# Slot values carried in the gather, and a second loop order for items 1 to 9, in a decoder step with a routed channel mixer

## The chip, the cores and the metric

The kernel runs on one core of one Trainium2 chip. The metric is the device time of one execution in microseconds; the runs shown are executions of the same program.

## The reference

The reference is one inference step of a single layer. 256 prompt tokens and 8 sample tokens, each a row of 1024 values, go through a token mixer (causal pooling beside retention) and then a routed channel mixer. All arithmetic is in 32-bit floats. The change lies in the routed mixer, which is, for the normalised and modulated rows `xf`:

```python
logits = xf @ w_router + b_router                       # 32 experts
top_val, top_idx = lax.top_k(logits, 4)
comb = sum(one_hot(top_idx) * softmax(top_val))          # weight of each expert for each row
for e in range(32):
    hh = xf @ w_expert_in[e] + b_expert_in[e]            # 1024 -> 2048
    act = swiglu(hh)                                     # clamped, 2048 -> 1024
    y += comb[:, e] * (act @ w_expert_out[e] + b_expert_out[e])
```

An expert's weights are 2048 x 1024 + 1024 x 1024 values, 12.6 MB. All 32 experts are needed.

## The kernel before

Up to about 510 us the kernel computes the modulation, the token mixer and the router. The rest is the routed mixer, which works in items. An item is up to 32 rows ("slots") that go to one expert; an expert with more than 32 rows has several items, one after the other. With these inputs there are 49 items: experts 0 to 6 have 1, 3, 3, 2, 2, 2 and 2 of them, so expert 1 has items 1 to 3, expert 2 items 4 to 6, expert 3 items 7 and 8, expert 4 items 9 and 10.

The weights of one expert come in six chunks of 2 MB, each into its own buffer `moe_ring[j]`: chunks 0 to 3 are the first layer, 4 and 5 the second. SyncE issues the loads (L497 to L502, called at L520 to L525), expert after expert and chunk after chunk in that order. Ahead of each it waits until the last item of the expert before has used the same chunk:

```python
for e in range(1, E):
    due = sp.value_load(cum_i[0:1, e - 1:e], min_val=1, max_val=ITEMS)
    for j in range(CHUNKS):
        sp.wait_ge(chunk_used[j], due)
        expert(e, j)
```

TensorE raises `chunk_used[j]` behind its last matmul on chunk j of an item, in `hidden` (L969, chunks 0 to 3) and in `outward` (L985, chunks 4 and 5).

For item q, TensorE runs `item(q)` (L1020). `biases` opens the sum of the first layer in bank 0. `hidden(j)` adds chunk j: 16 matmul records with four 32-column groups side by side. Between chunks 0 and 1 `turn_hidden(q - 1)` turns the activated hidden values of the item before. After chunk 1 comes `outward(q - 1)`, the second layer of the item before, and then `gather(q + 1)` (L935), which picks the next item's rows out of `rows` by matmuls with a 0/1 selection `picked`. After chunks 2 and 3, `turn_gathered(q + 1)` turns the gathered rows so that they can be the stationary operand of the next item, and `pick(q + 1)` (L947) uses the same selection on a small table `slot_v` to get the token number and the router's weight of each slot.

VectorE builds the selection (`choose`, L1605), takes the gathered rows and adds the shift (`take_gathered`, L1614), takes token numbers and weights (`take_slots`, L1609), and makes the clamped SwiGLU (`make_act`, L1618) with a sigmoid from ScalarE. ScalarE copies the linear half of the first layer and the turned rows (`squash`, L1231), the turned hidden values, and scales the second layer's output by the slots' weights (`take_outward`, L1245). GpSimd spreads the bias columns and adds the scaled rows to `moe_rows` in HBM by an indirect DMA (`scatter`, L1806); it prepares the next item's bias column when that DMA has landed. The last items are summed on chip.

Of the kernel before, what the change touches and what calls it, by code (L numbers as in the profile page):

```python
# [35 lines left out]
E = 32  # L36
TOPK = 4
LIMIT, ALPHA, EPS = 7.0, 1.702, 1e-6
# [19 lines left out]
SLOTS = 32  # L58
SIDES = P // SLOTS
QUARTER = D // SIDES  # L60
OVERS = 8
ITEMS = E + T * TOPK // SLOTS
SLOT_STEPS = 2
DUES, BASES = 264, 384
ACC = 4
FED_OUT, FED_SAMPLES, FED_ROWS, FED_ALL = (2, 7, 10), (3, 8), 6, 11
BEGIN_AT = 24
SUM_ROWS, SUM_SAMPLES, SUM_ALL = 5, (2, 4, 6), 7
CHUNKS = 6
GAMMA = [float(np.exp(np.log(np.float32(1) - np.float32(2) ** np.float32(-5 - h)))) for h in range(HEADS)]  # L70
# [50 lines left out]
def trunk_kernel(nc, x_prompt, x_sample, c_prompt, c_sample, state_pool, state_ret, w_ada, b_ada, norm1_g, w_in,  # L121
# [7 lines left out]
    with ctx:  # L129
# [9 lines left out]
        def new(name, shape, dt=F32):  # L139
            t = at(name, shape, top[0], dt)  # L140
            top[0] += size(shape, dt)
            return t
# [78 lines left out]
        glu_g = new("glu_g", [2 * SLOTS, COL])  # L221
        glu_l = new("glu_l", [2 * SLOTS, COL])
        glu_s = new("glu_s", [2 * SLOTS, COL])
# [4 lines left out]
        sh_sample = new("sh_sample", [TS, D])  # L228
        lin = at("lin", [2 * SLOTS, COL], h_at)
        assert top[0] <= v_at  # L230
        rows_at = top[0] = v_at
        rows = new("rows", [P, 3, D])
        assert top[0] <= v_at + 12544
        top[0] = v_at + 12544
        over_n = new("over_n", [E, OVERS])
# [7 lines left out]
        item_i = new("item_i", [P, ITEMS + 1], I32)  # L243
# [24 lines left out]
        picked = new("picked", [P, 3, P])  # L268
        bias_sel = new("bias_sel", [96, SLOTS], BF16)
        slot_v = new("slot_v", [P, 3, E, 2])  # L270
# [10 lines left out]
        rstd3 = new("rstd3", [P, 3])  # L281
# [46 lines left out]
        def sem(name):  # L328
            return ctx.enter_context(nc.semaphore(name))
# [45 lines left out]
        rows_ready = sem("rows_ready")  # L375
# [1 line left out]
        counted, items_summed, dues_ready, dues_summed, xg_taken = sem("counted"), sem("items_summed"), sem("dues_ready"), sem("dues_summed"), sem("xg_taken")  # L377
        moe_loaded = [sem(f"moe_loaded{s}") for s in range(CHUNKS)]
        chunk_used = [sem(f"chunk_used{s}") for s in range(CHUNKS)]
        picked_ready, slots_ready, slots_taken = sem("picked_ready"), sem("slots_ready"), sem("slots_taken")  # L380
        bias_sel_ready, xg_ready, xg_turned, xgT_ready = sem("bias_sel_ready"), sem("xg_ready"), sem("xg_turned"), sem("xgT_ready")
        hidden_taken, glu_ready, sig_ready, glu_step, act_ready = sem("hidden_taken"), sem("glu_ready"), sem("sig_ready"), sem("glu_step"), sem("act_ready")
        act_turned, act_taken = sem("act_turned"), sem("act_taken")
# [3 lines left out]
        last_rows_ready = sem("last_rows_ready")  # L387
# [149 lines left out]
        def _(pe):  # L537
# [270 lines left out]
            for j in range(2):  # L808
                a = (ring[2], ring[1])[j]
# [47 lines left out]
            for j in range(2):  # L857
# [5 lines left out]
                for m in range(4):  # L863
                    n = 4 * j + m
# [69 lines left out]

            def gather(q, first=False):  # L935
                pe.wait_ge(picked_ready, 3 * q + 3)
                for t, (t0, n) in enumerate(TILES):
                    if first and t < 2:
                        pe.wait_ge(rows_ready, 2 * t + 2)
                    elif first:  # L940
                        pe.wait_ge(last_rows_ready, 2)
                    for g in range(SIDES):
                        mm = nc.tensor.matmul(side(1, g)[:, 0:QUARTER], picked[0:n, t, 0:SLOTS], rows[0:n, t, g * QUARTER:(g + 1) * QUARTER],  # L943
                                              start=(t == 0), stop=(t == 2))
                mm.then_inc(xg_ready, 1)

            def pick(q, e):  # L947
                pe.wait_ge(picked_ready, 3 * q + 3)
                for t in range(3):
                    values = slot_v[:, t, 0, :] if e is None else slot_v[:, t, bass.ds(e, 1), :].rearrange("p a b -> p (a b)")  # L950
                    mm = nc.tensor.matmul(ps[:, 1, QUARTER:QUARTER + 2], picked[:, t, :], values, start=(t == 0), stop=(t == 2))  # L951
                mm.then_inc(slots_ready, 1)

            def turn_gathered(q):
# [5 lines left out]
            def side(bank, g):  # L960
                return ps[SLOTS * g:SLOTS * (g + 1), bank, :]
# [45 lines left out]
            items_due()  # L1007
            hidden(1, 0)
            pe.wait_ge(routes_ready, 1)
            pick(0, None)  # L1010
            hidden(2, 0)
            prev = pe.value_load(last_i[0:1, 0:1], min_val=E - 2, max_val=ITEMS - 2)
            second = pe.value_load(item_i[0:1, 1:2], min_val=0, max_val=E - 1)
            pe.wait_ge(slots_taken, SLOT_STEPS)
            pick(1, second)
            gather(1)
            hidden(3, 0)
            turn_gathered(1)
# [1 line left out]
            def item(q, kept=False):  # L1020
                before = pe.value_load(item_i[0:1, bass.ds(q - 1, 1)], min_val=0, max_val=E - 1)
                e = pe.value_load(item_i[0:1, bass.ds(q, 1)], min_val=0, max_val=E - 1)
                after = pe.value_load(item_i[0:1, bass.ds(q + 1, 1)], min_val=0, max_val=E - 1)
                biases(q)
                pe.wait_ge(xgT_ready, q + 1)
                hidden(0, e)
                turn_hidden(q - 1)
                hidden(1, e)
                outward(q - 1, before)
                gather(q + 1)  # L1030
                hidden(2, e)
                hidden(3, e)
                if kept:
                    combine(0)
                turn_gathered(q + 1)
                pe.wait_ge(slots_taken, SLOT_STEPS * q + SLOT_STEPS)
                pick(q + 1, after)

            with pe.Fori(1, BEGIN_AT) as q:
                item(q)  # L1040
            sums_begun()
            with pe.Fori(BEGIN_AT, prev) as q:
# [31 lines left out]
        def _(act_e):  # L1074
# [140 lines left out]
            act_e.wait_ge(rstd3_ready, 1)  # L1215
            for t in range(2):
                for h in range(2):
                    nc.scalar.activation(rows[:, t, h * COL:(h + 1) * COL], ps[:, 2 * t + h, :], ACT.Copy, scale=rstd3[:, t:t + 1]).then_inc(rows_ready, 1)
            act_e.wait_ge(state_ready, EARLY_STATES + 1)
            nc.scalar.copy(late_stage[:, 0, :], ps[:, 6, :]).then_inc(state_taken, 1)  # L1220
            act_e.wait_ge(state_ready, EARLY_STATES + 2)
# [6 lines left out]
                act_e.wait_ge(xg_turned, q + 1)  # L1228
                nc.scalar.copy(xgT[:].rearrange("p a s -> p (a s)"), ps[:, 3, 0:2 * P]).then_inc(xgT_ready, 1)

            def squash(q, last=False):  # L1231
                act_e.wait_ge(chunk_used[3], q + 1)
                nc.scalar.copy(lin[:], ps[2 * SLOTS:P, 0, :]).then_inc(lin_ready, 1)  # L1233
                act_e.wait_ge(lin_ready, q + 1)
                act_e.sem_inc(hidden_taken, 1)
                if not last:
                    take_gathered(q + 1)
                act_e.wait_ge(glu_ready, q + 1)
                nc.scalar.activation(glu_s[:], glu_g[:], ACT.Sigmoid, scale=ALPHA).then_inc(sig_ready, 1)

            def take_hidden(q):
                act_e.wait_ge(act_turned, q + 1)
# [19 lines left out]
            act_e.wait_ge(routes_ready, 1)  # L1262
            prev = act_e.value_load(last_i[0:1, 0:1], min_val=E - 2, max_val=ITEMS - 2)
            squash(0)
            with act_e.Fori(1, prev) as q:
                take_hidden(q - 1)
                take_outward(q - 1)
                squash(q)
# [28 lines left out]
        def _(dve):  # L1297
# [270 lines left out]
                ts(picked[:, t, :], const("slot"), rankm[:, t, 0:1], None, ALU.is_equal).then_inc(picked_ready, 1)  # L1568
            for h in range(2):
                cols = slice(h * COL, (h + 1) * COL)  # L1570
                stt(rows[0:TS, 2, cols], ps[0:TS, (7, 4)[h], :], rstd3[0:TS, 2:3], sh_sample[:, cols], ALU.mult, ALU.add).then_inc(last_rows_ready, 1)
            dve.wait_ge(counted, 1)
            step(ts(over_n[:], const("over", E), ps[0:E, 6, 0:1], None, ALU.is_lt))
            step(nc.vector.tensor_reduce(item_n[:], over_n[:], AX, ALU.add))
# [30 lines left out]
            def choose(q, e):  # L1605
                for t in range(3):
                    ts(picked[:, t, :], const("slot"), item_base[:, bass.ds(q, 1)], rankm[:, t, bass.ds(e, 1)], ALU.add, ALU.is_equal).then_inc(picked_ready, 1)  # L1607

            def take_slots(q, at_q):  # L1609
                dve.wait_ge(slots_ready, q + 1)  # L1610
                ts(slots_u[:, at_q], ps[:, 1, QUARTER:QUARTER + 1], const("skip"), None, ALU.add).then_inc(slots_taken, 1)
                cp(slots_w[:, at_q], ps[:, 1, QUARTER + 1:QUARTER + 2]).then_inc(slots_taken, 1)

            def take_gathered(q):  # L1614
                dve.wait_ge(xg_ready, q + 1)
                tt(xg[:], ps[:, 1, 0:QUARTER], sh_q[:], ALU.add).then_inc(xg_taken, 1)  # L1616

            def make_act(q):  # L1618
                dve.wait_ge(chunk_used[3], q + 1)
# [8 lines left out]
                dve.wait_ge(sig_ready, q + 1)  # L1628
                tt(act[:], glu_l[:], glu_s[:], ALU.mult).then_inc(act_ready, 1)

            take_slots(0, slice(0, 1))
            with dve.Fori(0, prev) as q:
                after = dve.value_load(item_i[0:1, bass.ds(q + 1, 1)], min_val=0, max_val=E - 1)
                dve.wait_ge(slots_ready, q + 1)
                choose(q + 1, after)
                take_gathered(q + 1)
                make_act(q)
                take_slots(q + 1, bass.ds(q + 1, 1))

            def spread_slots(q):  # L1640
                step(cp(slot_f[:], slots_u[:, bass.ds(q, 1)]))
# [12 lines left out]
                step(tt(sample_sum[:], sample_sum[:], ps[0:SIDES * TS, 2, QUARTER:2 * QUARTER], ALU.add))  # L1654

            last = dve.value_load(item_i[0:1, bass.ds(prev + 1, 1)], min_val=0, max_val=E - 1)
            dve.wait_ge(slots_ready, prev + 1)
            choose(prev + 1, last)
            step(nc.vector.memset(slot_samples[:], 0.0))
            step(nc.vector.memset(sample_sum[:], 0.0))  # L1660
# [3 lines left out]
            dve.wait_ge(gates_in, 16 * 2 * SIDES)  # L1664
            gate_outward(prev - 1)
            make_act(prev)
            take_slots(prev + 1, bass.ds(prev + 1, 1))
            add_samples(0)
            dve.sem_inc(sum_fed, 1)
            spread_slots(prev)  # L1670
# [202 lines left out]
```

## Time and profile before

| | us |
|---|---|
| median of 3 runs | 1525.83 |
| lowest, highest | 1522.2, 1526.97 |
| profiled execution | 1525.55 |
| its span | 1523.6 |
| PE matmul busy | 1271.9 (83%) |
| DVE busy | 359.4 (24%) |
| ACT busy | 300.9 (20%) |
| POOL busy | 184.3 (12%) |

The chain of work that ended last is put down to PE for 56% of the span and to DMA for 40%. The busy share of an engine is a mean over a span whose stages have different limits. A busy PE is not PE at its peak, since matmuls are pipelined and their ends are modelled.

### The profile page before, as it was taken

What the parts mean: (1) busy time and instruction counts of PE and PEld (TensorE: products, weight loads), DVE (VectorE), ACT (ScalarE), POOL (GpSimd) and SP (SyncE); (2) the same over time, 40 slices, a digit from 0 to 9 for tenths busy, and PEclk for the clock granted to TensorE, in tenths of its full rate; (3) what the DMA queues carried; (4) which work ended last, traced back from release to release, by engine and by line L of the source; (5) the groups of instructions that cost most, each with busy time, mean ns of one, the idle gap of its engine ahead of it and who ended that gap; (6) DMA issues with size and microseconds to landing.
All of it is one profiled execution on the core that took longest, in us unless ns stands there. A gap on an engine that the chain in (4) does not pass through costs nothing.

```text
span 1523.6 us, 27763 instructions
## 1 busy us (share of the span) xinstructions
PE 1271.9 (83%) x11002; PEld 702.5 (46%) x11004; DVE 359.4 (24%) x777; ACT 300.9 (20%) x624; POOL 184.3 (12%) x305
## 2 busy tenths in 40 slices
PE   6999999999999889999964599586968666964596
PEld 2777888776887434443421144232423222321143
DVE  1023114333631422222211122111322112211123
ACT  3000122442100222222211122121212111211112
POOL 0240100110180011111100011000100000000010
PEclk9999999999999899999977799897989878887698
DMA  9876734999546488699999999999999999999994
GB/s 366 306 286 227 263 117 160 394 398 388 182 140 269 152 319 337 273 412 420 410 428 425 427 420 421 424 422 426 421 420 420 429 415 419 409 429 424 426 416 200
DMA packets 77150, 534.80 MB, mean 351 GB/s; under 512 B 6602, under 2 KB 7778, under 8 KB 50257
## 3 DMA queue, kind: packets, MB, share of 16 engines
q1 hardware_dynamic: 67314, 502.91, 80.6%
q0 software_dynamic: 9408, 30.43, 6.0%
q10 hardware_dynamic: 391, 0.93, 0.2%
q8 instruction: 27, 0.44, 0.1%
q14 instruction: 10, 0.08, 0.0%
HBM read 509.04 MB, written 27.69 MB: 352 GB/s over the span
## 4 chain that ended last, share of the span: by engine, by line
PE 56%; DMA 40%; DVE 1%; SPq 1%; issue 1%; ACT 0%; POOL 0%; DVEq 0%; POOLq 0%; ACTq 0%
DMA ring<-in_w_expert_in_dram 22%; PE ps L785 16%; PE ps L974 12%; DMA moe_ring<-in_w_expert_out_dram 10%; PE ps L996 9%; DMA moe_ring<-in_w_expert_in_dram 3%; PE ps L539 2%; PE ps L943 2%; PE ps L827 2%; PE ps L868 2%; PE ps L834 2%; PE ps L814 2%; DMA ring<-in_w_ada_dram 2%; DMA ring<-in_state_ret_dram 1%; DMA sample_rows<-moe_rows 1%; PE ps L586 1%
## 5 line engine op out<-in xcount | busy, mean ns | idle before, releaser
L974 PE MATMUL ps<-ring,xgT 128*32 128x512 f32 x2352 | 322.3, 671 | 173.8 <-DMA ring<-in_w_expert_in_dram 173.2
L785 PE MATMUL ps<-hT,ring 128*128 128x264 f32 x1152 | 267.7, 391 | 3.2 <-ACT hT L1103 2.9
L785 PEld LDWEIGHTS ps<-hT,ring 128*128 128x128 f32 x1152 | 218.4, 192 | 55.2 <-issue 16.8
L974 PEld LDWEIGHTS ps<-ring,xgT 128*32 128x32 f32 x2352 | 66.8, 117 | 314.2 <-DMA ring<-in_w_expert_in_dram 181.1
L996 PE MATMUL ps<-moe_ring,actT 128*32 128x256 f32 x3136 | 181.8, 381 | 3.8 <-DMA moe_ring<-in_w_expert_out_dram 3.7
L1616 DVE TENSOR_TENSOR xg<-ps,sh_q 128x256 f32<-128x256 f32 x48 | 20.4, 425 | 545.4 <-PE ps L943 545.4
L1251 ACT ACTIVATE ostage<-ps,slots_w 32x256 f32<-32x256 f32 x184 | 85.8, 466 | 273.8 <-PE ps L996 272.1
L996 PEld LDWEIGHTS ps<-moe_ring,actT 128*32 128x32 f32 x3136 | 99.4, 111 | 86.0 <-issue 18.1
L974 PE MATMUL ps<-moe_ring,xgT 128*32 128x512 f32 x784 | 94.9, 602 | 26.9 <-DMA moe_ring<-in_w_expert_in_dram 26.9
L943 PE MATMUL ps<-rows,picked 128*32 128x256 f32 (+1 forms) x1176 | 80.1, 386 | 0.3 <-DVE picked L1568 0.3
L1243 ACT COPY actT<-ps 128x256 f32<-128x256 f32 x49 | 18.2, 372 | 310.3 <-PE ps L539 310.3
L1620 DVE TENSOR_SCALAR glu_g<-ps 64x512 f32<-64x512 f32 x49 | 33.4, 682 | 178.0 <-PE ps L974 178.0
L1804 POOL CAST bias_sel<-ct 96x32 bf16 x48 | 10.0, 209 | 532.3 <-PE ps L974 296.1
L1233 ACT COPY lin<-ps 64x512 f32<-64x512 f32 x49 | 28.5, 582 | 190.3 <-PE ps L974 190.3
L974 PEld LDWEIGHTS ps<-moe_ring,xgT 128*32 128x32 f32 x784 | 23.0, 110 | 93.0 <-DMA moe_ring<-in_w_expert_in_dram 49.9
L1813 POOL DMA_INDIRECT moe_rows<-ostage,slot_u x46 | 61.4, 1335 | 32.9 <-issue 32.9
L539 PEld LDWEIGHTS ps<-ct,act 64*128 64x128 f32 x196 | 27.1, 209 | 52.7 <-issue 52.7
L943 PEld LDWEIGHTS ps<-rows,picked 128*32 128x32 f32 (+1 forms) x1176 | 32.7, 108 | 38.0 <-issue 20.0
L1607 DVE TENSOR_SCALAR picked<-ct,item_base,rankm 128x128 f32<-128x128 f32 x144 | 41.2, 343 | 24.7 <-issue 24.7
L1809 POOL COPY slot_u<-slots_u 128x1 uint32 x46 | 8.5, 184 | 282.7 <-ACT ostage L1251 282.7
L1356 DVE COPY projT<-ps 128x264 f32<-128x264 f32 x20 | 8.7, 433 | 131.1 <-PE ps L785 131.0
L951 PEld LDWEIGHTS ps<-slot_v,picked 128*128 128x128 f32 x294 | 37.7, 196 | 2.9 <-issue 2.9
(322 smaller groups left out, 1167.3 us busy)
## 6 DMA issues: line engine op xcount, KB each, us to landing
ring<-in_w_expert_in_dram SPq DMA_DIRECT2D x96, 2048.0 KB, 12.7
moe_ring<-in_w_expert_out_dram SPq DMA_DIRECT2D x64, 2048.0 KB, 12.5
moe_ring<-in_w_expert_in_dram SPq DMA_DIRECT2D x32, 2048.0 KB
ring<-in_w_in_dram SPq DMA_DIRECT2D x18, 2048.0 KB, 12.1
ring<-in_w_ada_dram SPq DMA_DIRECT2D x12, 2048.0 KB, 8.7
ring<-in_state_ret_dram SPq DMA_DIRECT2D x8, 1024.0 KB, 10.5
vslot<-in_state_ret_dram SPq DMA_DIRECT2D x8, 1024.0 KB, 11.5
out_dram<-ring POOLq DMA_DIRECT2D x8, 1024.0 KB, 8.8
```

Source lines behind the costliest of these rows:

```text
L539: return nc.tensor.transpose(out, in_, ident[0:in_.shape[0], 0:in_.shape[0]])
L785: mm = nc.tensor.matmul(ps[:, j, 0:T], ring[s][:, k, j * P:(j + 1) * P], hT[:, k, :], start=(k == 0), stop=(k == KC - 1))
L814: mm = nc.tensor.matmul(ps[:, bank, 0:T], a[:, k, m * P:(m + 1) * P], projT[:, Q0 + k, :], start=(k == 0), stop=(k == KC - 1))
L827: mm = nc.tensor.matmul(ps[:, bank, 0:T], b0[:, k, m * P:(m + 1) * P], projT[:, V0 + k, :], start=(k == 0), stop=False)
L943: mm = nc.tensor.matmul(side(1, g)[:, 0:QUARTER], picked[0:n, t, 0:SLOTS], rows[0:n, t, g * QUARTER:(g + 1) * QUARTER], start=(t == 0), st ...
L951: mm = nc.tensor.matmul(ps[:, 1, QUARTER:QUARTER + 2], picked[:, t, :], values, start=(t == 0), stop=(t == 2))
L974: mm = nc.tensor.matmul(side(0, g), xgT[:, a, j * SLOTS:(j + 1) * SLOTS], w[:, a, g * COL:(g + 1) * COL], start=False, stop=(j == 3 and a ...
L996: mm = nc.tensor.matmul(side(2, g)[:, 0:QUARTER], actT[:, a, h * SLOTS:(h + 1) * SLOTS], w[:, a, g * QUARTER:(g + 1) * QUARTER], start=Fal ...
L1251: mv = nc.scalar.activation(ostage[:, g * QUARTER:(g + 1) * QUARTER], ps[side, 2, 0:QUARTER], ACT.Copy, scale=slots_w[side, bass.ds(q, 1)])
L1607: ts(picked[:, t, :], const("slot"), item_base[:, bass.ds(q, 1)], rankm[:, t, bass.ds(e, 1)], ALU.add, ALU.is_equal).then_inc(picked_ready, 1)
L1620: ts(glu_g[:], ps[0:2 * SLOTS, 0, :], LIMIT, None, ALU.min).then_inc(glu_ready, 1)
L1813: pool.indirect_dma_start(out=moe_rows, out_offset=bass.IndirectOffsetOnAxis(ap=slot_u[0:SLOTS, 0:1], axis=0), in_=ostage[:], in_offset=No ...
```

## The change

`rows` gets two columns more behind each quarter of 256 columns. VectorE's `choose` copies the slot values of the item's expert into them, so that `gather` brings token number and weight along with the rows; `pick` goes, except for item 0, where `first_slots` does it. `take_slots` follows `take_gathered` directly. TensorE's items 1 to 9 run in a loop of their own with another order, and ScalarE's have a loop to match; items from 10 on keep the order of before.

```diff
+DENSE_END = 10
-        rows = new("rows", [P, 3, D])
+        rows = new("rows", [P, 3, SIDES, QUARTER + 2])
 # TensorE
             def gather(q, first=False):
                 pe.wait_ge(picked_ready, 3 * q + 3)
+                if not first:
+                    pe.wait_ge(values_ready, q)
+                    pe.wait_ge(slots_taken, SLOT_STEPS * q)
+                cols = QUARTER if first else QUARTER + 2
...
-                        mm = nc.tensor.matmul(side(1, g)[:, 0:QUARTER], picked[0:n, t, 0:SLOTS], rows[0:n, t, g * QUARTER:(g + 1) * QUARTER],
+                        mm = nc.tensor.matmul(side(1, g)[:, 0:cols], picked[0:n, t, 0:SLOTS], rows[0:n, t, g, 0:cols],
...
-            pick(0, None)
+            first_slots()
             hidden(2, 0)
...
-            pe.wait_ge(slots_taken, SLOT_STEPS)
-            pick(1, second)
             gather(1)
...
             def item(q, kept=False):
...
                 turn_gathered(q + 1)
-                pe.wait_ge(slots_taken, SLOT_STEPS * q + SLOT_STEPS)
-                pick(q + 1, after)
-
-            with pe.Fori(1, BEGIN_AT) as q:
+            def dense_item(q):
...
+                biases(q)
+                pe.wait_ge(xgT_ready, q + 1)
+                hidden(0, e)
+                turn_hidden(q - 1)
+                hidden(1, e)
+                hidden(2, e)
+                hidden(3, e)
+                gather(q + 1)
+                outward(q - 1, before)
+                turn_gathered(q + 1)
+
+            with pe.Fori(1, DENSE_END) as q:
+                dense_item(q)
+            with pe.Fori(DENSE_END, BEGIN_AT) as q:
                 item(q)
 # ScalarE (squash is cut into take_linear, take_gathered, take_sigmoid)
-            with act_e.Fori(1, prev) as q:
+            with act_e.Fori(1, DENSE_END) as q:
+                take_hidden(q - 1)
+                take_linear(q)
+                take_sigmoid(q)
+                take_gathered(q + 1)
+                take_outward(q - 1)
+            with act_e.Fori(DENSE_END, prev) as q:
                 take_hidden(q - 1)
                 take_outward(q - 1)
                 squash(q)
 # VectorE
             def choose(q, e):
                 for t in range(3):
                     ts(picked[:, t, :], ...).then_inc(picked_ready, 1)
+                cp(rows[:, :, :, QUARTER:QUARTER + 2], slot_v[:, :, bass.ds(e, 1), :].broadcast_to([P, 3, SIDES, 2])).then_inc(values_ready, 1)
...
             def take_gathered(q):
                 dve.wait_ge(xg_ready, q + 1)
                 tt(xg[:], ps[:, 1, 0:QUARTER], sh_q[:], ALU.add).then_inc(xg_taken, 1)
+                take_slots(bass.ds(q, 1))
...
             with dve.Fori(0, prev) as q:
                 after = dve.value_load(item_i[0:1, bass.ds(q + 1, 1)], min_val=0, max_val=E - 1)
-                dve.wait_ge(slots_ready, q + 1)
+                dve.wait_ge(xg_ready, q + 1)
                 choose(q + 1, after)
                 take_gathered(q + 1)
                 make_act(q)
-                take_slots(q + 1, bass.ds(q + 1, 1))
```

## Rows read from the trace of the kernel before

**Rows 1.** The page's 40 slices of the span: GB/s that the DMA engines moved.
```profile
GB/s 366 306 286 227 263 117 160 394 398 388 182 140 269 152 319 337 273 412 420 410 428 425 427 420 421 424 422 426 421 420 420 429 415 419 409 429 424 426 416 200
```

**Rows 2.** Stretches: start:end, length; busy per engine; PE clock, DMA share, GB/s.
```profile
564.00:565.00 1.00, 1.00 (x20) 0.49 (x16) 0.00 (x0) 0.00 (x0) 0.00 (x0) 1.00 0.12 49
577.00:578.00 1.00, 1.00 (x13) 0.36 (x16) 0.46 (x2) 0.37 (x1) 0.21 (x1) 1.00 1.38 262
608.00:609.00 1.00, 1.00 (x16) 0.28 (x12) 0.00 (x0) 0.00 (x0) 0.00 (x0) 1.00 0.54 229
622.00:623.00 1.00, 1.00 (x13) 0.39 (x16) 0.37 (x2) 0.37 (x1) 0.21 (x1) 1.00 1.23 229
622.00:1490.00 868.00, 659.13 (x7378) 272.64 (x7378) 166.53 (x438) 159.85 (x335) 80.38 (x173) 0.87 1.01 420
```

**Rows 3.** The chain of waits in order of time: start, length, what it was.
```profile
539.39 16.22 DMA moe_ring<-in_w_expert_in_dram
555.65 3.10 PE ps L974 x16
...
596.89 14.30 DMA moe_ring<-in_w_expert_out_dram
...
672.12 14.51 DMA moe_ring<-in_w_expert_out_dram
```

**Rows 4.** Timeline of SP's issues: start, length, what (x3 is chunks 0 to 2).
```profile
576.55 9.66 SPq L502 DMA_DIRECT2D ring<-in_w_expert_in_dram  x3
...
621.48 9.65 SPq L502 DMA_DIRECT2D ring<-in_w_expert_in_dram  x3
...
651.64 9.79 SPq L502 DMA_DIRECT2D ring<-in_w_expert_in_dram  x3
...
681.91 10.36 SPq L502 DMA_DIRECT2D ring<-in_w_expert_in_dram  x3
```

**Rows 5.** The chain of waits through items 2 and 3, all of it on PE.
```profile
564.67 0.11 PE ps L989 x4
564.78 3.45 PE ps L996 x64
568.24 1.43 PE ps L943 x24
569.66 3.57 PE ps L974 x32
573.23 0.43 PE ps L539 x2
573.67 0.56 PE ps L951 x6
574.23 0.33 PE ps L967 x4
...
574.57 1.92 PE ps L974 x16
576.49 0.62 PE ps L539 x4
...
578.97 0.11 PE ps L989 x4
```

**Rows 6.** Timeline of PE: start, busy, instructions [idle before and what ended it].
```profile
518.51 2.80 PE L943 MATMUL ps<-rows,picked 128*32 128x256 f32 x24 [0.28 <-DVE picked L1568]
...
601.04 1.92 PE L974 MATMUL ps<-moe_ring,xgT 128*32 128x512 f32 x16 [0.93 <-DMA moe_ring<-in_w_expert_in_dram]
```

**Rows 7.** All 192 expert weight loads: issue to landing.
```profile
DMA to landing us min/median/max: 7.6/12.5/26.1
```

**Rows 8.** Timeline of the other engines, in items 3 and 4.
```profile
575.20 0.68 DVE L1629 TENSOR_TENSOR act<-glu_l,glu_s 64x512 f32<-64x512 f32 x1
...
595.38 0.21 POOL L1804 CAST bias_sel<-ct 96x32 bf16 x1 [8.07 <-issue]
```

More of the change, by code:

```diff
@@ L379, in trunk_kernel @@
         chunk_used = [sem(f"chunk_used{s}") for s in range(CHUNKS)]
-        picked_ready, slots_ready, slots_taken = sem("picked_ready"), sem("slots_ready"), sem("slots_taken")
+        picked_ready, values_ready, slots_ready, slots_taken = sem("picked_ready"), sem("values_ready"), sem("slots_ready"), sem("slots_taken")
         bias_sel_ready, xg_ready, xg_turned, xgT_ready = sem("bias_sel_ready"), sem("xg_ready"), sem("xg_turned"), sem("xgT_ready")
@@ L942, in gather, with first_slots @@
                     for g in range(SIDES):
-                        mm = nc.tensor.matmul(side(1, g)[:, 0:QUARTER], picked[0:n, t, 0:SLOTS], rows[0:n, t, g * QUARTER:(g + 1) * QUARTER],
+                        mm = nc.tensor.matmul(side(1, g)[:, 0:cols], picked[0:n, t, 0:SLOTS], rows[0:n, t, g, 0:cols],
                                               start=(t == 0), stop=(t == 2))
                 mm.then_inc(xg_ready, 1)
-            def pick(q, e):
-                pe.wait_ge(picked_ready, 3 * q + 3)
+            def first_slots():
                 for t in range(3):
-                    values = slot_v[:, t, 0, :] if e is None else slot_v[:, t, bass.ds(e, 1), :].rearrange("p a b -> p (a b)")
-                    mm = nc.tensor.matmul(ps[:, 1, QUARTER:QUARTER + 2], picked[:, t, :], values, start=(t == 0), stop=(t == 2))
+                    mm = nc.tensor.matmul(ps[:, 1, QUARTER:QUARTER + 2], picked[:, t, :], slot_v[:, t, 0, :], start=(t == 0), stop=(t == 2))
                 mm.then_inc(slots_ready, 1)
@@ L1009, in _ @@
             pe.wait_ge(routes_ready, 1)
-            pick(0, None)
+            first_slots()
             hidden(2, 0)
             prev = pe.value_load(last_i[0:1, 0:1], min_val=E - 2, max_val=ITEMS - 2)
-            second = pe.value_load(item_i[0:1, 1:2], min_val=0, max_val=E - 1)
-            pe.wait_ge(slots_taken, SLOT_STEPS)
-            pick(1, second)
             gather(1)
@@ L1022, in item @@
                 e = pe.value_load(item_i[0:1, bass.ds(q, 1)], min_val=0, max_val=E - 1)
-                after = pe.value_load(item_i[0:1, bass.ds(q + 1, 1)], min_val=0, max_val=E - 1)
                 biases(q)
@@ L1035, in item @@
                 turn_gathered(q + 1)
-                pe.wait_ge(slots_taken, SLOT_STEPS * q + SLOT_STEPS)
-                pick(q + 1, after)
-            with pe.Fori(1, BEGIN_AT) as q:
+            def dense_item(q):
+                before = pe.value_load(item_i[0:1, bass.ds(q - 1, 1)], min_val=0, max_val=E - 1)
+                e = pe.value_load(item_i[0:1, bass.ds(q, 1)], min_val=0, max_val=E - 1)
+                biases(q)
[11 more added lines that the diff above has]
+            with pe.Fori(DENSE_END, BEGIN_AT) as q:
                 item(q)
@@ L1217, in _ @@
                 for h in range(2):
-                    nc.scalar.activation(rows[:, t, h * COL:(h + 1) * COL], ps[:, 2 * t + h, :], ACT.Copy, scale=rstd3[:, t:t + 1]).then_inc(rows_ready, 1)
+                    nc.scalar.activation(rows[:, t, 2 * h:2 * h + 2, 0:QUARTER], ps[:, 2 * t + h, :].rearrange("p (g n) -> p g n", g=2), ACT.Copy, scale=rstd3[:, t:t + 1]).then_inc(rows_ready, 1)
             act_e.wait_ge(state_ready, EARLY_STATES + 1)
@@ L1229, in take_gathered, with take_linear @@
                 nc.scalar.copy(xgT[:].rearrange("p a s -> p (a s)"), ps[:, 3, 0:2 * P]).then_inc(xgT_ready, 1)
-            def squash(q, last=False):
+            def take_linear(q):
                 act_e.wait_ge(chunk_used[3], q + 1)
@@ L1235, in squash, with take_sigmoid @@
                 act_e.sem_inc(hidden_taken, 1)
+            def take_sigmoid(q):
+                act_e.wait_ge(glu_ready, q + 1)
+                nc.scalar.activation(glu_s[:], glu_g[:], ACT.Sigmoid, scale=ALPHA).then_inc(sig_ready, 1)
+            def squash(q, last=False):
+                take_linear(q)
                 if not last:
                     take_gathered(q + 1)
-                act_e.wait_ge(glu_ready, q + 1)
-                nc.scalar.activation(glu_s[:], glu_g[:], ACT.Sigmoid, scale=ALPHA).then_inc(sig_ready, 1)
+                take_sigmoid(q)
             def take_hidden(q):
@@ L1264, in _ @@
             squash(0)
-            with act_e.Fori(1, prev) as q:
+            with act_e.Fori(1, DENSE_END) as q:
+                take_hidden(q - 1)
+                take_linear(q)
+                take_sigmoid(q)
+                take_gathered(q + 1)
+                take_outward(q - 1)
+            with act_e.Fori(DENSE_END, prev) as q:
                 take_hidden(q - 1)
@@ L1570, in _ @@
                 cols = slice(h * COL, (h + 1) * COL)
-                stt(rows[0:TS, 2, cols], ps[0:TS, (7, 4)[h], :], rstd3[0:TS, 2:3], sh_sample[:, cols], ALU.mult, ALU.add).then_inc(last_rows_ready, 1)
+                stt(rows[0:TS, 2, 2 * h:2 * h + 2, 0:QUARTER], ps[0:TS, (7, 4)[h], :].rearrange("p (g n) -> p g n", g=2), rstd3[0:TS, 2:3],
+                    sh_sample[:, cols].rearrange("p (g n) -> p g n", g=2), ALU.mult, ALU.add).then_inc(last_rows_ready, 1)
             dve.wait_ge(counted, 1)
@@ L1607, in choose, with take_slots @@
                     ts(picked[:, t, :], const("slot"), item_base[:, bass.ds(q, 1)], rankm[:, t, bass.ds(e, 1)], ALU.add, ALU.is_equal).then_inc(picked_ready, 1)
-            def take_slots(q, at_q):
-                dve.wait_ge(slots_ready, q + 1)
+                cp(rows[:, :, :, QUARTER:QUARTER + 2], slot_v[:, :, bass.ds(e, 1), :].broadcast_to([P, 3, SIDES, 2])).then_inc(values_ready, 1)
+            def take_slots(at_q):
                 ts(slots_u[:, at_q], ps[:, 1, QUARTER:QUARTER + 1], const("skip"), None, ALU.add).then_inc(slots_taken, 1)
@@ L1629, in make_act @@
                 tt(act[:], glu_l[:], glu_s[:], ALU.mult).then_inc(act_ready, 1)
-            take_slots(0, slice(0, 1))
+            dve.wait_ge(slots_ready, 1)
+            take_slots(slice(0, 1))
             with dve.Fori(0, prev) as q:
                 after = dve.value_load(item_i[0:1, bass.ds(q + 1, 1)], min_val=0, max_val=E - 1)
-                dve.wait_ge(slots_ready, q + 1)
+                dve.wait_ge(xg_ready, q + 1)
                 choose(q + 1, after)
@@ L1656, in _ @@
             last = dve.value_load(item_i[0:1, bass.ds(prev + 1, 1)], min_val=0, max_val=E - 1)
-            dve.wait_ge(slots_ready, prev + 1)
+            dve.wait_ge(xg_ready, prev + 1)
             choose(prev + 1, last)
@@ L1666, in _ @@
             make_act(prev)
-            take_slots(prev + 1, bass.ds(prev + 1, 1))
             add_samples(0)
```

## The prediction, before the result was known

> **What bounds the kernel now.** I read the slices of the span first, then the stretches by DMA share, then the chain of waits with SP's issues. In the slices the reader is to see that the weight stream runs at about 420 GB/s from the 18th slice on and much slower before [rows 1]. The stretches place the change: from 622 to 1490 us the DMA engines are busy without a break at 420 GB/s [rows 2], so whatever happens earlier, the end is "when the last load of the early items lands, plus the bytes behind it at a fixed rate". Before 622 there are two pauses, read off the 1-us stretches: 564.2 to 577.2 and 608.6 to 622.2, together 26.6 us [rows 2]. They exist because experts 1 and 2 have three items each and PE needs about 14.3 us per item (the second layer of one item begins at 564.67, that of the next at 578.97) [rows 5], 43 us per expert against 30.2 us of loading (c0 of experts 3 and 5 issued at 621.48 and 681.91, half of that) [rows 4]. I write c0 to c5 for an expert's six chunks; c4 and c5 are the second layer. Chunk buffers are single, so a chunk of the next expert is asked for when the last item of this one has used it.
>
> **The change, part by part.** Times of one load, from rows: four chunks into an empty queue take 24.5 us from issue to the landing of the fourth (576.55 to 601.04), two more 10.2 (landing at 611.19) [rows 3, 4, 6]; so a chunk is 5.1 us, plus 4.1 fixed. A chunk alone is then 9.2 us, but the quickest load took 7.6 [rows 7]; for one or two chunks into an empty queue I take 8.4 and 13.5, with the bounds 7.6/12.7 and 9.2/14.3.
>
> *Removed:* the pick matmuls, 0.56 us of PE per item [rows 5]. Nine times in items 1 to 9, 5.0 us; in later items it goes into waiting for loads. Ahead of item 1 the pick and a wait for VectorE go too (under 1 us), but item 1 then waits for c3 of expert 1, which lands at 555.61 as before [rows 3].
>
> *Added at nearly nothing:* two columns more in a gather (256 to 258, 1.43 us becomes 1.44); one VectorE copy of 24 elements a partition per item. The trace has no such copy there; the smallest matching steps are under one `act` step of 0.68 us [rows 8], so 0 to 0.7. It follows the selection for an item that PE gathers only after a second layer or four chunks more, 3.5 us or later, in both loops; without that cover it would cost at most 0.7 x 48 = 34 us, all of it before DMA waits. The slot values are now taken right behind the gather, earlier than before, so the wait that the gather gains is over when it comes. A dense item lets VectorE begin its glu steps only after the gather: five steps of at most 0.68 us [rows 8], 3.4 us, against 3.45 us of second layer and the 2.7 us from there to the turn of `act`. ScalarE's copy of the turned rows now stands after the sigmoid and is exposed behind the biases: I price it 0.1 us an item (0.44 us of copy and semaphores against 0.33 of biases [rows 5]; 0 to 0.4). Behind it in ScalarE's queue waits the scaling of the outputs, then GpSimd's scatter; the scatter holds back the next bias column by 8.07 us [rows 8], which with the steps in front of it I take to fit into an item of 13.8 us; if not, I allow 0.5 us an item, 4.5 in all, inside the range.
>
> *Moved:* the second layer of the preceding item, 0.11 + 3.45 us, and the gather, 1.43 us [rows 5], from between c1 and c2 to behind c3. Where all weights are there this changes nothing. At the first item of an expert (items 1, 4, 7 and 9) it changes the loading. Now the second layer stands in front of c2, so c4 and c5 of the old expert are given back while c2 and c3 of the new one are still arriving: SP asks for them in time, and c4 and c5 land 10.2 us after c3. In the new order PE first has to wait for c3, use it, gather, and only then give back c4 and c5. SP issues in order, so everything behind c4 waits too. And the 5 us of PE work which lay beside the arrival of c3 (item 4 still waited 0.93 us for it [rows 6]) come after it.
>
> The sum, as a ladder. Each c3 comes after a wait of about 3 us, so its 16 matmuls take 3.1 us as they do at 555.65 after such a wait, not 1.8 [rows 3]; c4 is free 1.85 us into the second layer, c5 at 3.56. From the end of the second layer to the end of the next chunk 0: turn 0.43, copy 0.44, chunk 1.8. From one chunk 0 to the end of that item's gather 9.2 us (four chunks of 1.8, turn 0.62, gather 1.45).
> - Expert 1: c3 lands 555.6, used 558.75, gather to 560.2, c4 asked for at 562.05, end of item 1's second layer 563.75. c5 lands 575.55. Item 3 reaches the end of chunk 0 at 580.05 instead of 576.5: c0 of expert 2 is 3.5 us late.
> - Expert 2: c3 580.1 + 24.5 = 604.6, used 607.7, gather 609.15, c4 asked for at 611.05, c5 lands 624.55 (before 611.19). c0 of expert 3 at 629.05 instead of 621.48.
> - Expert 3: c3 653.55, used 656.65, c4 asked for at 660.0, c5 lands 673.5. Items are now two per expert, so c0 to c3 of expert 4 are already queued behind it (asked for from 664) and land until 673.5 + 4 x 5.1 = 693.9.
> - Expert 4: used 697.0, gather 698.45, c4 asked for at 700.35, c5 lands 713.85. Before it landed at 686.63 [rows 3]. From here both kernels keep the queue full (c0 of expert 5 is asked for before c5 of expert 4 has landed: 681.91 now [rows 4], about 705 then).
> So everything behind lands 27.2 us later. No DMA-bound item can give that back, and the end follows the stream. The profiled execution took 1525.55 us for a span of 1523.6, 0.3 us under the median of 1525.83: 1525.55 + 27.2 = 1552.8.
>
> Bounds of the ladder: with c3 at full clock (1.8 us, 1.3 less at four experts) and the quicker landing (0.8 less at the two experts whose c5 is on the path) it is 6.8 less, +20.4. With the slower landing it is 30.2, and with the four gathers as slow as the one at 518.51 after waits, 2.80 us [rows 6], 5.6 more, +35.8.
>
> What the Trainium skill says beside two of these. TensorE: Matmul & The Clock Gate, section HAM oscillation, advises doing all K tiles together before waiting for a DMA, so that the engine stays at its fast clock. This is the case for the new order, and by it c3 would lose nothing: 5.2 us less, some 1547.6. The trace agrees only where the weights are there. DMA: Bandwidth & Descriptors, section Anatomy of one DMA, gives about 2.0 us of fixed cost (for the GpSimd queue), most of it the wait for the write to be confirmed. The rows here show 2.5 to 4.1; by the page's figure four chunks would take 22.4 us and two 12.2, and c5 of expert 4 would land at 707.0, +20.4, an estimate, 1546.0.
>
> **Rivals.**
> - *Faster: the late second-layer loads fall into the two pauses and PE sets the pace.* Then 0.56 - 0.1 us per item is kept, nine times: -4.1 us, 1521.4. For it: six of the nine items belong to experts with 43 us of PE work for 30.2 us of loads, and 26.6 us of pauses could take up delays. It decides if c2 and c3 have landed when PE comes to them in the first item of an expert. Against it: item 4 waited for c3 with 5 us of other work in front. 8%.
> - *No difference:* the delay arises but is absorbed later, 1525.6. It needs breaks in the stream after 622; DMA is at 1.01 [rows 2]. That the new loop changes nothing since the same loads are waited for is the same number. 5%.
> - *Half:* loads into an empty queue go faster than any row here, and the pace recovers within experts 3 and 4 (two items of PE work, 27.6 us, under 30.2 of loads): only the 7.6 us of experts 1 and 2, and a part of what follows, +8 to +18, about 1539. 12%.
> - *Forecast:* +20.4 to +35.8, 1546 to 1561, 72%; beyond it 3%.
>
> **How the numbers follow.** About 0.3% (4.6 us) is what a measurement of this kernel tells from no change. The forecast, the half and the worse case are slower: 87%; 5% within; 8% faster. The range, 1541 to 1563, holds the forecast, half of the "half" and most of the rest above.
>
> **What would show it.** Right: SP asks for c4 of experts 1 to 4 some 6.5 us after c3 of the same expert has landed; DMA pauses of 8 to 10 us that begin at about 553, 602, 651 and 691, besides those of some 7 us ahead of c0 of experts 2 and 3; c0 of expert 5 some 25 us after 681.9; PE waiting for c2 and c3 in items 4, 7 and 9; from 720 on the same rate of 420 GB/s; a tail of the same length. Wrong: c0 of expert 5 issued before 690, or the stream above 430 GB/s behind it; if items 4, 7 and 9 do not wait for c3 the mechanism is wrong, and if they wait but c4 is asked for while c3 is in flight, the order is not what I read.

## The result, and the profile after

The changed kernel is slower: 1555.7 us (4 runs, 1551.8 to 1559.1) against 1525.7, a ratio of 1.0208 with a 95% interval of 1.018 to 1.0237; run again beside the experiments (E8), 1.0196 (1.0169 to 1.0224). The forecast was 1553. The profiled execution took 1551.77 us for a span of 1550.0, 26.2 us more than the profiled one of before.

The 40 slices of the changed kernel, GB/s; they answer to [rows 1].

```profile
GB/s 368 300 276 237 274 85 194 398 404 344 185 137 272 209 224 327 238 318 396 420 425 427 423 425 417 420 409 426 424 424 423 425 425 415 415 423 422 427 419 184
```

A slice is 38 to 39 us. The full rate is there in the 18th slice before (412) and in the 20th after (420, with 396 in the 19th), and it is the same from there on. The stretches of the changed kernel that answer to [rows 2] (last two columns: DMA share, GB/s):

```profile
555.00:560.00 5.00, 4.68 (x68) 1.93 (x72) 1.26 (x5) 0.60 (x2) 0.00 (x0) 1.00 0.00 0
...
605.00:610.00 5.00, 5.00 (x90) 2.40 (x82) 3.25 (x9) 1.00 (x2) 0.00 (x0) 1.00 0.25 49
...
650.00:655.00 5.00, 4.65 (x68) 1.93 (x72) 1.22 (x5) 0.58 (x1) 0.21 (x1) 1.00 0.00 0
...
690.00:695.00 5.00, 5.00 (x56) 1.67 (x52) 0.80 (x4) 0.58 (x1) 0.00 (x0) 0.70 0.00 0
700.00:1515.00 815.00, 583.51 (x6473) 222.38 (x6466) 153.73 (x433) 145.03 (x304) 74.56 (x160) 0.87 1.01 421
```

Four stretches in which the engines move nothing, or nearly so, while PE is busy: one at the first item of each of experts 1 to 4. In the chain of waits each is the piece of PE work between a landing of c3 and the next issue (it answers to [rows 3]):

```profile
585.17 17.58 DMA moe_ring<-in_w_expert_in_dram
602.75 0.04 issue
602.79 1.92 PE ps L977 x16
604.72 1.44 PE ps L948 x24
606.15 0.22 PE ps L992 x4
606.38 3.45 PE ps L999 x64
...
666.26 22.37 DMA moe_ring<-in_w_expert_in_dram
688.63 0.04 issue
688.67 3.64 PE ps L977 x16
692.32 1.81 PE ps L948 x24
694.13 0.22 PE ps L992 x4
694.35 3.51 PE ps L999 x64
697.86 0.02 issue
697.88 12.15 DMA moe_ring<-in_w_expert_out_dram
```

L977 is a first-layer chunk, L948 the gather, L999 the second layer. SP's issues show the rest: the first line of each pair is c4 and c5 of an expert, the second c0 to c2 of the next (compare [rows 4]).

```profile
608.18 2.05 SPq L503 DMA_DIRECT2D moe_ring<-in_w_expert_out_dram  x2
626.71 4.51 SPq L503 DMA_DIRECT2D ring<-in_w_expert_in_dram  x3
...
655.74 2.05 SPq L503 DMA_DIRECT2D moe_ring<-in_w_expert_out_dram  x2
660.35 4.52 SPq L503 DMA_DIRECT2D ring<-in_w_expert_in_dram  x3
...
696.15 2.05 SPq L503 DMA_DIRECT2D moe_ring<-in_w_expert_out_dram  x2
700.87 16.45 SPq L503 DMA_DIRECT2D ring<-in_w_expert_in_dram  x3
```

c3 of expert 2 lands at 602.75 and c4 is asked for at 608.18. In the kernel before, c4 of expert 2 was asked for at 595.16, and c3 landed at 601.04. c5 of expert 4 lands at 710.03 (697.88 + 12.15) instead of 686.63 [rows 3], 23.4 us later. From there to the end of the span it is 840.0 us against 837.0.

### The profile page after: what moved, and what is told of

Same layout as the page of the kernel before. It is cut to its first block, busy times and chain, and to the rows that moved or that the text cites. A ratio compares the mean times of both kernels' runs of the same rounds, so it can differ in the third digit from the quotient of the medians.

```text
span 1550.0 us, 27044 instructions
## 1 busy us (share of the span) xinstructions
PE 1253.7 (81%) x10714; PEld 668.9 (43%) x10716; DVE 358.6 (23%) x825; ACT 300.0 (19%) x624; POOL 184.9 (12%) x305
## 4 chain that ended last, share of the span: by engine, by line
PE 54%; DMA 41%; DVE 2%; SPq 1%; issue 1%; ACT 0%; POOL 0%; DVEq 0%; POOLq 0%; ACTq 0%
DMA ring<-in_w_expert_in_dram 23%; PE ps L786 15%; PE ps L977 11%; DMA moe_ring<-in_w_expert_out_dram 10%; PE ps L999 9%; DMA moe_ring<-in_w_expert_in_dram 5%; PE ps L948 2%; PE ps L828 2%; PE ps L869 2%; PE ps L835 2%; PE ps L815 2%; PE ps L540 2%; DMA sample_rows<-moe_rows 1%; DMA ring<-in_state_ret_dram 1%; DMA ring<-in_w_ada_dram 1%; PE ps L587 1%
## 5 line engine op out<-in xcount | busy, mean ns | idle before, releaser
L977 PE MATMUL ps<-ring,xgT 128*32 128x512 f32 x2352 | 322.1, 672 | 201.4 <-DMA ring<-in_w_expert_in_dram 199.2
L977 PEld LDWEIGHTS ps<-ring,xgT 128*32 128x32 f32 x2352 | 66.7, 117 | 347.6 <-DMA ring<-in_w_expert_in_dram 211.4
L999 PE MATMUL ps<-moe_ring,actT 128*32 128x256 f32 x3136 | 182.9, 383 | 11.7 <-DMA moe_ring<-in_w_expert_out_dram 11.4
L999 PEld LDWEIGHTS ps<-moe_ring,actT 128*32 128x32 f32 x3136 | 98.7, 111 | 92.2 <-DMA moe_ring<-in_w_expert_out_dram 17.4
L977 PE MATMUL ps<-moe_ring,xgT 128*32 128x512 f32 x784 | 95.5, 605 | 30.9 <-DMA moe_ring<-in_w_expert_in_dram 30.9
L948 PE MATMUL ps<-rows,picked 128*32 128x258 f32 (+3 forms) x1176 | 81.0, 390 | 0.5 <-DVE picked L1593 0.3
L1830 POOL CAST bias_sel<-ct 96x32 bf16 x48 | 10.4, 217 | 528.2 <-PE ps L977 276.6
L977 PEld LDWEIGHTS ps<-moe_ring,xgT 128*32 128x32 f32 x784 | 22.9, 110 | 99.4 <-DMA moe_ring<-in_w_expert_in_dram 56.4
L948 PEld LDWEIGHTS ps<-rows,picked 128*32 128x32 f32 (+1 forms) x1176 | 33.1, 109 | 44.5 <-issue 27.1
L1161 ACT ACTIVATE outer<-ps,projT 128x512 f32<-128x512 f32 x64 | 38.6, 693 | 1.8 <-DVE ring L1495 1.8
```

The costliest lines, as they stand in the source:

```text
L948: mm = nc.tensor.matmul(side(1, g)[:, 0:cols], picked[0:n, t, 0:SLOTS], rows[0:n, t, g, 0:cols], start=(t == 0), stop=(t == 2))
L977: mm = nc.tensor.matmul(side(0, g), xgT[:, a, j * SLOTS:(j + 1) * SLOTS], w[:, a, g * COL:(g + 1) * COL], start=False, stop=(j == 3 and a ...
L999: mm = nc.tensor.matmul(side(2, g)[:, 0:QUARTER], actT[:, a, h * SLOTS:(h + 1) * SLOTS], w[:, a, g * QUARTER:(g + 1) * QUARTER], start=Fal ...
L1161: nc.scalar.activation(outer[:, n % 2, c, :], ps[:, 4 + n % 2, :], ACT.Copy, scale=projT[:, K0 + 2 * h + c, TP + b:TP + b + 1]).then_inc(o ...
```

## The experiments

Ten runs. E1 to E4 shared one chip and one set of runs of the kernel before, as did E5 to E8, and E9 and E10.

**E1: slot values in the gather, old order.**

```diff
-            with pe.Fori(1, DENSE_END) as q:
-                dense_item(q)
-            with pe.Fori(DENSE_END, BEGIN_AT) as q:
+            with pe.Fori(1, BEGIN_AT) as q:
                 item(q)
 # and one loop of ScalarE from 1 to prev
```

> Slot values stay in the gather, but items 1 to 9 run in the old order on TensorE and ScalarE. Theory (the order delays the loads of chunks 4 and 5): the loss goes whole; c0 of expert 5 is asked for at 680 to 682 us as before, and the time is 1523 to 1526, about 1 us under before, since the pick matmuls (0.56 us) no longer stand in the PE-bound items. Rival (VectorE's copy of the slot values, the wider gather and its two new waits cost the time): it stays at 1550 to 1556.

Measured: 1524.4 us, ratio 0.9996 (0.9986 to 1.0005); c0 of expert 5 asked for at 680.07 (681.91 before). The carried slot values cost nothing and gain nothing that can be measured; the 1 us of gain that I expected is not there. The whole loss belongs to the order.

**E2: the second layer back between chunks 1 and 2, the gather still behind chunk 3.**

```diff
                 hidden(1, e)
+                outward(q - 1, before)
                 hidden(2, e)
                 hidden(3, e)
                 gather(q + 1)
-                outward(q - 1, before)
```

> The loop of items 1 to 9 and ScalarE's loop stay, the gather stays behind chunk 3, but the second layer of the preceding item goes back between chunks 1 and 2. Theory: c4 and c5 of each expert are asked for while c3 of the same expert is still in flight, the DMA pauses after c3 go, and the time is 1523 to 1528. Rival (ScalarE's new order and the exposed copy of the turned rows, some 0.3 us an item, and VectorE's later start): most of the loss stays, 1540 or more. Rival (the late gather itself costs it): 1535 to 1550.

Measured: 1546.2 us, 1.0135 (1.0118 to 1.0153). The first half of the expectation came true: c4 of expert 2 was asked for at 602.87, before c3 was used (606.07), and the DMA pause behind c3 is gone. The time missed; it lies in the ranges of both rivals, which E9 tells apart. The timeline of PE at the end of an ordinary item tells why:

```profile
573.11 1.62 PE L948 MATMUL ps<-rows,picked 128*32 128x258 f32 x24
575.28 0.51 PE L540 MATMUL ps<-ct,xg 128*128 128x128 f32 x2 [0.55 <-DVE xg L1642]
577.39 0.47 PE L970 MATMUL ps<-bsplit,bias_sel 96*32 96x512 bf16 x4 [1.60 <-issue]
577.63 3.57 PE L977 MATMUL ps<-ring,xgT 128*32 128x512 f32 x16
```

The gather now stands directly ahead of the turn that needs it. VectorE's shift, then its clamp behind it, and ScalarE's turn come bare (0.55 and 1.60 us idle), and chunk 0 takes 3.57 us instead of 1.9, at a granted clock of 0.53 (577.6 to 581.2; 1.00 is 2.4 GHz). Items here take 15.7 to 17.5 us from chunk 0 to chunk 0, and c0 of expert 5 is asked for at 701.24, 19.3 us late. The second layer between gather and turn was the cover which the prediction had named (3.4 us of glu steps against 3.45); this kernel takes it away. So it does not isolate what it was meant to.

**E3: the gather back between chunks 1 and 2, the second layer still behind chunk 3.**

```diff
                 hidden(1, e)
+                gather(q + 1)
                 hidden(2, e)
                 hidden(3, e)
-                gather(q + 1)
                 outward(q - 1, before)
```

> The mirror image: in items 1 to 9 the gather goes back between chunks 1 and 2, the second layer stays behind chunk 3. Theory: c4 is asked for 1.45 us earlier after c3 than in the changed kernel, at four experts, so 4 to 6 us come back and the rest of the loss stays, 1545 to 1550. Rival (the gather behind chunk 3 is what delays): back to 1525 to 1530.

Measured: 1547.8 us, 1.0152 (1.0136 to 1.0167), as the theory had it: c4 of experts 2 and 4 asked for at 606.45 and 691.01, and three quarters of the loss remain. At expert 4, c4 follows the landing of c3 by 3.9 us, where the changed kernel takes at least 5.4. By the ratios 6.7 to 8.5 us come back, a little more than the 4 to 6 that I expected. The late second layer is the larger part; the gather in front of it lengthens the same pause.

**E4: old order at items 1, 4, 7 and 9, new order at 2, 3, 5, 6 and 8.**

```diff
-            with pe.Fori(1, DENSE_END) as q:
-                dense_item(q)
+            for q in range(1, DENSE_END):
+                (item if q in (1, 4, 7, 9) else dense_item)(q)
```

> Items 1, 4, 7 and 9, the first ones of experts 1 to 4, run in the old order on TensorE, items 2, 3, 5, 6 and 8 in the new one; all else as changed. Theory: the new order costs only at the first item of an expert, so the time is back at 1521 to 1526, and could be 1 to 3 us under before. Rival (each item in the new order costs about 3 us): five of nine remain, 1538 to 1545.

Measured: 1525.5 us, 1.0003 (0.9992 to 1.0014). Five of nine items keep the new order and nothing of the loss is left: the cost sits in the first items of experts.

**E5: the opposite of E4** (`dense_item if q in (1, 4, 7, 9) else item`).

> The opposite of the mixed kernel: items 1, 4, 7 and 9 (first of experts 1 to 4) in the new order, items 2, 3, 5, 6 and 8 in the old one. Theory (only the first item of an expert costs, through c4 and c5): all of the loss is there, 1548 to 1560, perhaps a little above the changed kernel, since an old-order item behind a new-order one asks for the late c4 and c5 sooner. Rival (each item in the new order costs about 3.3 us): four of nine, about 1539.

Measured: 1574.1 us, 1.0315 (1.0289 to 1.0341). The rival (1539) is out, and the theory's direction holds, but it is 14 us over its upper end. PE's timeline in item 2:

```profile
568.95 1.93 PE L999 MATMUL ps<-moe_ring,actT 128*32 128x256 f32 x32 [1.39 <-DMA moe_ring<-in_w_expert_out_dram]
574.18 3.62 PE L999 MATMUL ps<-moe_ring,actT 128*32 128x256 f32 x32 [3.30 <-DMA moe_ring<-in_w_expert_out_dram]
```

An old-order item behind a new-order one wants the late c4 and c5 one gather and two chunks sooner and stands for them, and the half layer behind the second wait takes 3.62 us instead of 1.93, at a granted clock of 0.51 (574.2 to 577.5). That delays the next chunk 0 as well: c4 of expert 4 is asked for at 717.93, 47.5 us after the 670.39 of before. I had foreseen the wait and not its size.

**E6: the new order for items 1 to 23** (`DENSE_END = 24`).

> The new order for items 1 to 23 instead of 1 to 9. Nine more experts begin in the added items. Theory: there the stream has no pause to hide a late c4, so each costs the pause after c3: landing 2.6, chunk 1.8 to 3.6, gather 1.45, half the second layer 1.85, issue and start 0.9, in all 8.6 to 10.4 us; nine times 77 to 94, on top of the 26 to 30 of the changed kernel: 1628 to 1650. Rival (3.3 us per item in the new order): 23 x 3.3 = 76, about 1602. Rival (it costs only while PE sets the pace): 1552 to 1560.

Measured: 1634.8 us, 1.0716 (1.0685 to 1.0748). Stretches of it, at the first item of expert 5 and over all the added items:

```profile
732.00:734.00 2.00, 0.66 (x8) 0.29 (x12) 0.00 (x0) 0.00 (x0) 0.00 (x0) 1.00 0.08 33
734.00:736.00 2.00, 2.00 (x28) 0.65 (x20) 0.00 (x0) 0.58 (x1) 0.00 (x0) 1.00 0.00 0
736.00:738.00 2.00, 2.00 (x40) 0.99 (x40) 1.23 (x5) 0.00 (x0) 0.00 (x0) 1.00 0.00 0
...
720.00:1220.00 500.00, 332.93 (x3478) 120.68 (x3478) 78.13 (x221) 76.90 (x165) 39.09 (x82) 0.83 0.86 354
```

c4 of expert 4 is asked for at 700.33, that of expert 13 at 1052.11: 39.1 us per expert instead of 30.2, so 8.9 us each, inside the 8.6 to 10.4 that I expected. Nine times 8.9 is 80; E6 is 76 over the changed kernel in the same set. Both rivals are far off.

**E7: the new order for items 1 to 3** (`DENSE_END = 4`).

> The new order for items 1 to 3 only, so one first item of an expert, followed by a DMA pause of about 13 us. Theory: the late c4 and c5 of expert 1 fall into that pause, and what is left is that c0 of expert 2 is asked for 3 to 4 us late: 1527 to 1531. Rival (3.3 us per item): 1535. Rival (every late c4 costs its whole pause): 1534 to 1536.

Measured: 1530.4 us, 1.0031 (1.0018 to 1.0044), which is 4.7 us, 2.7 to 6.7 by the interval. With only one such item, and a pause of DMA behind it, most of the late load is taken up: c0 of expert 3 is asked for at 623.88 instead of 621.48. E6 and E7 together are the two regimes: 8.9 us where the stream is full, about half in the one case where PE sets the pace.

**E8: the changed kernel again.**

> The changed kernel once more, unaltered, for a narrower interval and a second trace: 1552 to 1559, with c5 of expert 4 landing within 2 us of 710 and the stream behind it at 420 GB/s; what the executions differ by lies behind 720 us.

Measured: 1558.6 us; five executions of 1551.9, 1552.4, 1558.6, 1558.7 and 1558.8. The profiled one took 1558.6, and the expectation missed in it: c5 of expert 4 lands at 716.18, 6.2 us after the 710.03 of the first trace, so nearly all of the 6.8 us between the two traces lies ahead of 720 us. The chain of waits at expert 2, to be set beside the one above:

```profile
586.88 17.88 DMA moe_ring<-in_w_expert_in_dram
604.76 0.04 issue
604.81 3.64 PE ps L977 x16
608.45 2.39 PE ps L948 x24
610.84 0.22 PE ps L992 x4
611.07 3.46 PE ps L999 x64
```

The same matmuls, 1.92 there and 3.64 here, 1.44 there and 2.39 here. Stretch 600 to 614 us, first of the first trace, then of this one (PE clock is the third number from the right):

```profile
600.00:614.00 14.00, 10.91 (x142) 4.69 (x146) 3.85 (x11) 3.72 (x8) 0.79 (x4) 1.00 0.49 182
```

```profile
600.00:614.00 14.00, 11.36 (x116) 3.67 (x112) 2.90 (x7) 1.22 (x2) 0.21 (x1) 0.63 0.31 110
```

**E9: the old order on TensorE, ScalarE's new loop.**

```diff
                 hidden(1, e)
+                outward(q - 1, before)
+                gather(q + 1)
                 hidden(2, e)
                 hidden(3, e)
-                gather(q + 1)
-                outward(q - 1, before)
```

> TensorE's order of items 1 to 9 as before, with the slot values in the gather; of the new order only ScalarE's loop stays (linear half, sigmoid, turned rows, then the scaling). It splits the loss of the kernel with the second layer early. Theory: where no second layer stands between chunk 3 and the next item, ScalarE's copy of the turned rows waits for the sigmoid and shows; the kernel with the new order at new experts alone had 584.76 to 599.68, 14.9 us, for such an item where 13.8 would do. Six such items before the stream runs without a break: 5 to 7 us, 1529 to 1533; the other 13 to 16 us of that kernel came from its gather behind chunk 3. Rival (ScalarE's loop was all of it): 1543 or more. Rival (ScalarE's loop costs nothing): 1524 to 1526.

Measured: 1526.7 us, 1.0003 (0.9989 to 1.0016): the rival that ScalarE's loop costs nothing is right on the time. ScalarE's copy of the turned rows does stand bare, in the chain from one item to the next:

```profile
569.32 3.62 PE ps L977 x32
572.96 0.69 DVE glu_g L1647
...
574.33 0.38 ACT xgT L1242
574.71 0.12 issue
574.83 1.92 PE ps L977 x16
```

An item takes 14.9 us (chunk 0 at 559.92 and 574.83). But c0 of expert 2 to c0 of expert 3 takes 44.75 us, three such items without a wait for weights. In E1 it takes 45.3 (574.43 to 619.72): items of 14.3 us, and waits of 1.12 us for c3 and 0.85 us for c5. The shorter item only waits longer. Not every microsecond of PE in these items is on the path, and my six-fold count was wrong. With E9, what E2 loses is its bare gather, not ScalarE's order.

E9 and E3 differ in one thing only, the place of the second layer: 1.0003 against 1.0152, each against its own runs of before. From E3 to the changed kernel (1.0196 and 1.0208) only the gather moves. So the second layer behind chunk 3 is about three quarters of the loss, and the gather in front of it the rest.

**E10: E4, with ScalarE's order changing item by item.** As E4, and in ScalarE's loop `take_outward(q - 1)` and `squash(q)` at items 1, 4, 7 and 9.

> The mixed kernel (old order at items 1, 4, 7 and 9, new order at 2, 3, 5, 6 and 8), and ScalarE's order changes with TensorE's item by item. Theory: the 1.1 us at items 1 and 4 that stood bare in the mixed kernel go, so c0 of expert 3 is asked for 1 to 2 us earlier and the time is 1521 to 1525, at most 0.3% under before. Rival (ScalarE's order did not matter there): 1524 to 1527.

Measured: 1522.8 us, 0.9977 (0.9965 to 0.999), 3.5 us under before by the ratio and the only kernel under it beyond its interval. The time is as expected, the step is not where I put it: c0 of expert 3 is asked for at 618.48, no earlier than in E4 (618.45), and only c0 of expert 5 is earlier, 678.35 against 680.15. The profiled execution is the slowest of the twelve (1525.75), so its trace does not show where the gain arises. This kernel knows from the data which items begin an expert; a kernel for other inputs would have to find that out at run time.

## Why the prediction was right

- *The bound.* The stream behind 700 us runs at 421 GB/s with a share of 1.01, as before, and gives nothing back: right.
- *The removal of the pick.* Counted as 5.0 us less PE work in items 1 to 9, with an item of 13.8 us in the ladder. The item of the changed kernel takes 13.9 (chunk 0 at 577.28 and 591.22), so the ladder had that right. But the removal alone shortens nothing: an item of E1 takes 14.30 us (chunk 0 at 572.45 and 586.75) against 14.29 before, since PE then waits 0.43 us for VectorE ahead of the biases, and E1 gains under 0.15% by its interval.
- *The additions at nearly nothing.* The copy of the slot values and the wider gather: E1, right. ScalarE's loop: priced 0.1 us an item (0 to 0.4). In the changed kernel PE waits 0.3 to 0.37 us at the biases, and E9 finds no cost: inside the bound.
- *The late c4 and c5, once per expert.* E4 (first items old: no loss), E5 (first items alone: all of it and more) and E6 (8.9 us for each added expert) show it. That it is the second layer, which gives back c4 and c5, and not only the gather, is shown by E3 beside E9.
- *The ladder, rung by rung.* The times below are issues and landings, in us; the two columns on the right are the two traces of the changed kernel.

| | before | ladder | first trace | second trace |
|---|---|---|---|---|
| c4 of expert 1 asked for | 547.77 | 562.05 | 560.70 | 562.43 |
| c0 of expert 2 | 576.55 | 580.1 | 579.26 | 580.98 |
| c4 of expert 2 | 595.16 | 611.05 | 608.18 | 612.87 |
| c0 of expert 3 | 621.48 | 629.05 | 626.71 | 631.40 |
| c4 of expert 3 | 640.09 | 660.0 | 655.74 | 661.88 |
| c4 of expert 4 | 670.39 | 700.35 | 696.15 | 702.36 |
| c5 of expert 4 lands | 686.63 | 713.85 | 710.03 | 716.18 |

Every rung lies between the two traces. The terms: c4 asked for 6.5 us after c3's landing (measured 5.4 to 8.1), c4 to the landing of c5 13.5 us (13.9 at expert 4), c0 to the landing of c3 24.5 us (23.5 at expert 2). Two signs were a little off in the first trace: c0 of expert 5 is asked for at 700.87, 19 us after 681.91 and not 25 (706.96 in the second trace), and the pauses behind c3 of experts 2 and 3 last some 7 us, not 8 to 10. In the upper bound, four gathers of 2.80 instead of 1.45 us add 5.4, not 5.6.
- *The term that was mis-sized.* The chunk behind the wait for c3 was put at 3.1 us at all four experts. It takes 1.92 at three of them and 3.64 at one in the first trace, and 3.5 to 3.64 at all four in the second, where the gathers take 1.44 to 2.39. The average of the eight, 3.0, is about what was put; no single one is. Nor does the price follow the wait, as the prediction took it to: in the first trace waits of 3.56 and 3.51 us give 1.92, and one of 1.22 gives 3.64. The Trainium skill (TensorE: Matmul & The Clock Gate, HAM oscillation), weighed there, advises doing all K tiles before waiting for a DMA, so that the engine stays at its fast clock. These traces do not bear it out for the new order: PE waits between the four chunks, c3 takes 3.5 us or more in five of eight cases, and the granted clock over 600 to 614 us was 1.00 in one execution and 0.63 in the other. The Trainium skill's fixed cost of about 2.0 us, fitted for the GpSimd queue (DMA: Bandwidth & Descriptors, Anatomy of one DMA), is under what the loads show here: 13.9 us from issue to landing for two chunks of 5.1 leave 3.7.
- *Not foreseen:* 3.0 us between the landing of c5 of expert 4 and the end. 1.5 of it lie behind the landing of the sample rows, where the sum of the rows (L924 before, L925 after) takes 6.57 us instead of 5.31. The other 1.5, in 800 us of stream, I have not settled. In the first trace these 3.0 us make up for a ladder that is 3.8 us too long at c5 of expert 4 (23.4 against 27.2), so that its 1551.77 falls so near to 1552.8 is in part luck.
- *The rivals.* "Faster" needed c2 and c3 landed when PE comes to them; in the first trace items 4 and 7 wait 1.7 to 1.9 and 3.5 us for them. "No difference" needed slack in the stream behind 622 us; there is none. "Half" needed quicker loads or a recovery within experts 3 and 4: two chunks took 13.9 us, and the delay grew from 5.2 us at c0 of expert 3 to 23.4 at c5 of expert 4.

## What to carry to other kernels

With single buffers, the order of use is also the order of release: work that gives back a buffer must not be moved behind a wait for the transfer that stands ahead of that buffer's refill, or the queue runs dry for the whole round trip. Price such a move by the path "landing, work up to the release, issue, first bytes", once for each time that the queue can run empty, and look separately at the places where it has a pause anyway. When an experiment moves one step back, check what the moved step was covering before its time is read.

## What the runs showed that was not expected

- The nine executions of the changed kernel run from 1551.8 to 1559.1 us, seven of them within 1 us of either end, and the spread is made in the first items. At expert 3 PE waits 3.5 us for c3 in both traces, and the same 16 matmuls then take 1.92 us in the first and 3.51 in the second:

```profile
650.35 1.92 PE L977 MATMUL ps<-moe_ring,xgT 128*32 128x512 f32 x16 [3.51 <-DMA moe_ring<-in_w_expert_in_dram]
```

```profile
654.92 3.51 PE L977 MATMUL ps<-moe_ring,xgT 128*32 128x512 f32 x16 [3.50 <-DMA moe_ring<-in_w_expert_in_dram]
```

At expert 2 the second trace is at a granted clock of 0.50 from 601 to 610 us, which begins before c3 lands: its chunk c2 already takes 2.87 us, against 1.92 in the first. What decides between the two is not shown.
- Items of 14.9 us (E9) and of 14.3 us (E1) give the same time within 0.1%, although six of them stand in a stage where PE is busy nearly all the time: with the shorter items PE waits for c3 and c5.
